# The spread of summed receptance-key products over heads' rows as one rounded-form product

## The edit

The table of zeros and ones is copied by GpSimd into `selr`, twice, one copy on rows 0 to 31 and one on rows 32 to 63, as float32r; it lies over constants that are read for the last time when the couplings are masked. `rks` becomes a float32r tile of 64 rows: VectorE clears it early in the mixer, ScalarE writes the rounded high part on rows 0 to 15, VectorE the low part on rows 32 to 47. The spread is one float32r product over the 64 rows.

```diff
--- before.py
+++ after.py
@@ -105,6 +105,7 @@
         wlo = [at(f"w_lo{i}", [P, BIG * P], F32R) for i in range(2)]
         vec = at("vec", [P, KT, NVEC])
         con = at("con", [P, NCONST])
+        selr = at("selr", [2 * C, P * PAIRS], F32R, start=top[0] - 4 * NCONST + 4 * K_SCAN)
         spare = at("spare", [P, 8])
         cin = at("cin", [P, KT * 2 * SEQS])
         shin = at("shin", [P, KT * SEQS])
@@ -144,7 +145,7 @@
         fac = at("fac", [P, PAIRS, TS], start=o3 + 4 * PAIRS * TS)
         o4 = o3 + 8 * PAIRS * TS
         dend = at("dend", [P, PAIRS, PCHUNKS + SEQS], start=o4)
-        rks = at("rks", [HEADS, T], start=o4 + 4 * PAIRS * (PCHUNKS + SEQS))
+        rks = at("rks", [2 * C, T], F32R, start=o4 + 4 * PAIRS * (PCHUNKS + SEQS))
         one = at("one", [P, C], start=o4 + 4 * PAIRS * (PCHUNKS + SEQS) + 4 * T)
         centre = at("centre", [P, P], start=o4 + 4 * PAIRS * (PCHUNKS + SEQS) + 4 * T + 4 * C)
 
@@ -664,7 +665,10 @@
         bk_scaled = sem("bk_scaled")
         rk_ready = sem("rk_ready")
         rk_sum = sem("rk_sum")
+        rk_hi = sem("rk_hi")
         rk_kept = sem("rk_kept")
+        rk_zeroed = sem("rk_zeroed")
+        sel_split = sem("sel_split")
         z_done = sem("z_done")
         z_ready = sem("z_ready")
         z_stored = sem("z_stored")
@@ -1084,9 +1088,10 @@
 
             def spread_rk(b):
                 pe.wait_ge(rk_kept, 1)
+                pe.wait_ge(sel_split, 2)
                 if b:
                     pe.wait_ge(seq_ready, b)
-                pe.matmul(PS[:, 9 - Q_BANK[b], :NY], con[0:HEADS, K_SELT + P * b:K_SELT + P * b + P], rks[:, 14:],
+                pe.matmul(PS[:, 9 - Q_BANK[b], :NY], selr[:, P * b:P * b + P], rks[:, 14:],
                           start=True, stop=True).then_inc(rk_spread, 1)
 
             gate_group(0)
@@ -1245,7 +1250,8 @@
                 act.activation(bk[:, p, 8:].rearrange("p c h t -> p (c h t)"), PS[:, 3, :(CHUNKS - 8) * HD], ACT.Copy)\
                     .then_inc(kv_turned, 1)
             act.wait_ge(rk_sum, PAIRS)
-            act.activation(rks[:, :], PS[0:HEADS, 0, :T], ACT.Copy).then_inc(rk_kept, 1)
+            act.wait_ge(rk_zeroed, 1)
+            act.activation(rks[0:HEADS, :], PS[0:HEADS, 0, :T], ACT.Copy).then_inc(rk_hi, 1)
             x_hi(XV)
             split(12)
             act.wait_ge(mix_out, G_GROUP + 1)
@@ -1338,6 +1344,9 @@
                 pool.wait_ge(xx_all, k + 1)
                 pool.tensor_tensor(xx[:, k, seqs], shin[:, SEQS * k:SEQS * k + SEQS], hc[:, k, seqs],
                                    ALU.subtract).then_inc(xx_ready, 1)
+            pool.wait_ge(z_ready, 2 * PAIRS)
+            for j in range(2):
+                pool.tensor_copy(selr[C * j:C * j + C, :], con[0:C, K_SELT:K_SELT + P * PAIRS]).then_inc(sel_split, 1)
 
         def inverses(dve, split):
 
@@ -1423,6 +1432,7 @@
             dve.memset(ar[:, 0, :, 0:PAD], 0.0)
             for t in tmp[6:]:
                 dve.memset(t[:, 0:PAD], 0.0)
+            dve.memset(rks[:, :].bitcast(F32), 0.0).then_inc(rk_zeroed, 1)
             link(dve, dve.tensor_scalar(vec[:, :, V_OMKA:V_OMKA + 1], vec[:, :, V_KA:V_KA + 1], -1.0, 1.0,
                                         ALU.mult, ALU.add))
             for k in range(KT):
@@ -1499,6 +1509,10 @@
                 mixed(XV, k)
                 if k >= 3:
                     low(XV, k - 3)
+                if k == 4:
+                    dve.wait_ge(rk_hi, 1)
+                    dve.tensor_tensor(rks[C:C + HEADS, :], PS[0:HEADS, 0, :T], rks[0:HEADS, :].bitcast(F32),
+                                      ALU.subtract).then_inc(rk_kept, 1)
             for k in range(KT - 3, KT):
                 low(XV, k)
             split(12)
```

## The computation

```python
def step(S, inp):
    r_t, d_t, k_t, v_t, kk_t, b_t = inp
    S = (S * d_t[..., None, :]
         + jnp.einsum('bhij,bhj->bhi', S, -kk_t)[..., None] * b_t[..., None, :]
         + v_t[..., :, None] * k_t[..., None, :])
    return S, jnp.einsum('bhij,bhj->bhi', S, r_t)
...
yn = yn * ln_w.astype(f32) + ln_b.astype(f32)
bonus = jnp.sum(r_h * k_h * r_k.astype(f32), axis=-1, keepdims=True) * v_h
o = ((yn + bonus.reshape(bsz, t_len, D_MODEL)) * g.astype(f32)).astype(h.dtype)
return o @ w_o, ...
```

## Baseline

| what | us |
|---|---|
| median of 3 runs | 1454.3 (1453.43 to 1456.56) |
| span of the profiled execution | 1454.7 |
| TensorE products, busy | 1386.0 (95%) |
| VectorE, busy | 857.4 (59%) |
| ScalarE, busy | 584.8 (40%) |
| GpSimd, busy | 14.0 (1%) |

### One profiled run, no edit

One profiled execution on the slowest core, in us unless ns is written; L12 is line 12 of the kernel. 1 busy time (PEld: TensorE's weight loads), 2 busy tenths in 40 slices (PEclk: granted clock), 3 DMA queues, 4 the chain that ended last, 5 costly groups with the idle time before them and its releaser, 6 DMA issues.

```text
span 1454.7 us, 28485 instructions
## 1 busy us (share of the span) xinstructions
PE 1386.0 (95%) x11742; PEld 1347.4 (93%) x11742; DVE 857.4 (59%) x1295; ACT 584.8 (40%) x757; POOL 14.0 (1%) x28
## 2 busy tenths in 40 slices
PE   5999999698699998999999999999999999999997
PEld 5999999587689986899999999999999999999997
DVE  5555544776868366765555455555456867555543
ACT  5333333476344333353333354333333235333332
POOL 0000000300000000000000000000000000000000
PEclk9999999898899899999999999999999999999999
DMA  5444344232125211144443454443444444444342
GB/s 225 144 144 144 118 139 148 87 118 87 61 69 179 65 41 62 60 144 149 148 153 121 141 182 144 144 144 119 156 159 145 145 145 145 145 150 155 127 143 98
DMA packets 44220, 188.98 MB, mean 130 GB/s; under 512 B 15888, under 2 KB 17296, under 8 KB 28016
## 3 DMA queue, kind: packets, MB, share of 16 engines
q1 hardware_dynamic: 44144, 187.89, 37.3%
HBM read 182.65 MB, written 5.22 MB: 129 GB/s over the span
## 4 chain that ended last, share of the span: by engine, by line
PE 90%; DVE 4%; ACT 3%; issue 2%; POOL 1%; DMA 0%; DVEq 0%; ACTq 0%; SPq 0%
PE psum L337 49%; PE psum L369 22%; PE psum L813 4%; PE psum L507 4%; ACT w_hi L246 1%; PE psum L1048 1%; PE psum L839 1%; PE psum L999 1%; PE psum L974 1%; PE psum L885 1%; PE psum L1068 1%; PE psum L1032 1%; PE psum L1017 1%; PE psum L899 1%; PE psum L1081 1%
## 5 line engine op out<-in xcount | busy, mean ns | idle before, releaser
L251 DVE TENSOR_TENSOR w_lo<-w_raw,w_hi 128x2048 fp32r<-128x2048 f32 (+1 forms) x188 | 388.2, 2065 | 235.3 <-ACT w_hi L246 235.0
L337 PE MATMUL psum<-x_hi,w_hi 128*128 128x322 f32 (+2 forms) x1600 | 499.8, 312 | 16.3 <-DVE w_lo L251 16.3
L246 ACT ACTIVATE w_hi<-w_raw 128x2048 fp32r<-128x2048 f32 (+1 forms) x188 | 325.9, 1733 | 449.9 <-PE psum L337 227.2
L337 PE MATMUL psum<-x_hi,w_lo 128*128 128x322 f32 (+2 forms) x1600 | 500.5, 313 | 0.0
L337 PE MATMUL psum<-x_lo,w_hi 128*128 128x322 f32 (+2 forms) x1600 | 500.1, 313 | 0.0
L337 PEld LDWEIGHTS psum<-x_hi,w_hi 128*128 128x128 f32 x1600 | 303.9, 190 | 17.6 <-DVE w_lo L251 17.4
L337 PEld LDWEIGHTS psum<-x_hi,w_lo 128*128 128x128 f32 x1600 | 302.7, 189 | 0.0
L337 PEld LDWEIGHTS psum<-x_lo,w_hi 128*128 128x128 f32 x1600 | 301.8, 189 | 0.3
L369 PE MATMUL psum<-h_hi,w_lo 128*128 128x322 f32 (+2 forms) x704 | 219.8, 312 | 0.0
L369 PE MATMUL psum<-h_lo,w_hi 128*128 128x322 f32 (+2 forms) x704 | 219.2, 311 | 0.0
L369 PE MATMUL psum<-h_hi,w_hi 128*128 128x322 f32 (+2 forms) x704 | 218.8, 311 | 0.0
(11 more groups left out here) (207 smaller groups left out, 1361.0 us busy)
## 6 DMA issues: line engine op xcount, KB each, us to landing
w_raw<-in_gu SPq DMA_DIRECT2D x88, 1024.0 KB, 4.7
w_raw<-in_down SPq DMA_DIRECT2D x64, 704.0 KB, 4.1
w_raw<-in_mix SPq DMA_DIRECT2D x16, 1024.0 KB, 4.7
w_raw<-in_scin SPq DMA_DIRECT2D x12, 1024.0 KB, 4.7
w_raw<-in_wo SPq DMA_DIRECT2D x4, 1024.0 KB, 4.9
w_raw<-in_scout SPq DMA_DIRECT2D x4, 1024.0 KB, 4.7
s<-in_wkv SPq DMA_DIRECT2D x8, 256.0 KB, 3.4
out_wkvs<-s SPq DMA_DIRECT2D x8, 256.0 KB, 2.0
```

Source lines behind the costliest of these rows:

```text
L246: act.activation(whi[par][:, :tiles * P], raw[par][:, :tiles * P], ACT.Copy).then_inc(hi_ready, 1)
L251: dve.tensor_tensor(wlo[par][:, :n], raw[par][:, :n], whi[par][:, :n].bitcast(F32), ALU.subtract).then_inc(lo_ready, 1)
L337: last = pe.matmul(PS[:, banks[j], :n], w[:, (2 * k + j) * P:(2 * k + j + 1) * P], v[:, k, :n], start=(k == 0 and i == 0), stop=(k == KT - ...
```

## Expected

TensorE was taken to bound the chain of eleven state steps. Eight spreads, each shorter by 0.58 us, give 4.6 us and the added work costs nothing: 1454.3 - 4.6 = 1449.7 us, range 1446.5 to 1453.5.

## Timing with the edit

Run time stayed within half a per cent, down by 0.17%.

| | before | after |
|---|---|---|
| median of 14 runs, us | 1454.95 (1452.49 to 1457.22) | 1452.65 (1451.01 to 1454.91) |
| ratio after / before | | 0.9983, 95% interval 0.9976 to 0.9989 |
| span of the profiled execution, us | 1454.7 | 1449.3 |

The kernel became faster by 2.3 us; the interval allows 1.6 to 3.5 us (1454.95 x 0.0011 and x 0.0024). The two profiled executions differ by 5.4 us, more than twice that, so the spans can't be subtracted: the traces have to be compared stage by stage.

A forecast was written before the change was run, and what follows sets the result against it.

The forecast's parts named there:

- Bound and place: Chain of eleven state steps: TensorE itself bounds it, and the spread stands on its path in eight steps, 0.73 us each.
- The size of the gain: Spread in the state steps: falls from 0.73 to about 0.15 us, eight times 0.58, 4.6 us in all.
- The added work: Memset, subtraction of about 0.5 us on VectorE, two GpSimd copies, all outside the chain: nothing given back for them.
- The rival: Chain of state steps: granted clock falls to 0.50, twelve us at half clock cost 6 us, 1455.7 us; slower, chance 0.07.
- the case called likeliest: Whole kernel: faster by over 0.2%, chance 0.75, against 0.18 for within 0.2%.

## Review

### Why the prediction held in its mechanism and missed in one size

**Bound and place.** The prediction said that TensorE bounds the chain of state steps, that the spread stands on its path in eight of the eleven steps, and that what it gives up shortens the chain. That held: the spread's piece of the chain of waits fell by 0.39 us, the wait of VectorE for the products behind it fell by 0.39 us too (2.28 to 1.89), and most steps went from 8.30 to 8.36 us to 7.91 to 7.97. From the first spread to the output projection the chain became 3.1 us shorter (90.4 to 87.3).

**The size of the gain is the step that failed.** The prediction took the spread from 0.73 to 0.15 us with the rounded form, by the price of a product in the output projection, where 60 of them take 8.90 us: 0.58 us in each of eight steps, 4.6 us. The spread measured 0.34. In the projection each product's weight load starts beside the product ahead of it: loads of 0.19 us follow each other every 0.15 us, as the timeline of the kernel before shows:

```profile
595.04 0.19 PEld L507 LDWEIGHTS psum<-o_lo,w_hi 128*128 128x128 f32 x1
595.19 0.19 PEld L507 LDWEIGHTS psum<-o_hi,w_lo 128*128 128x128 f32 x1
595.34 0.19 PEld L507 LDWEIGHTS psum<-o_hi,w_hi 128*128 128x128 f32 x1
```

The spread stands alone behind 32 narrow products, whose own loads are back to back. The changed kernel's timeline of the weight loads around it:

```profile
513.48 0.43 PEld L1085 LDWEIGHTS psum<-uvs,kvm 64*64 64x64 f32 x12
513.98 0.18 PEld L1094 LDWEIGHTS psum<-rks,selr 64*128 64x128 f32 x1
514.32 0.66 PEld L1036 LDWEIGHTS psum<-uv,bk 64*64 64x64 f32 x20 [0.16 <-issue]
```

Its load begins just behind the last narrow load, which ends at 513.91, takes 0.18 us, and the next load begins another 0.16 us later, when the 322 columns are through. Runs that took the sum apart agree: with the product issued twice in a row the second cost 0.14 us; with 160 columns of the 322 the spread took 0.27; with a table of 64 columns, whose load takes 129 ns in place of 183, it took 0.29. So 0.34 is about 0.2 of exposed load and 0.14 to 0.16 of columns. The old form loads a table of the same 128 columns (182 ns), first in the same place, so the new form can't save that part. The kernel before has

```profile
517.38 0.29 PEld L1089 LDWEIGHTS psum<-rks,con 16*128 16x128 f32 x2
518.11 1.01 PEld L1032 LDWEIGHTS psum<-uv,bk 64*64 64x64 f32 x32 [0.44 <-issue]
```

Behind the first load, which ends at 517.56, it is 0.55 us to the next narrow load there, and 0.16 in the changed kernel: what the rounded form saves is columns, 0.39 us of them. The gain was 0.73 - 0.34 = 0.39 us a step, 3.1 us for eight, and not 4.6.

The Trainium skill, "TensorE: Matmul & The Clock Gate", section "LDWEIGHTS (loading the stationary operand)", says that a load's time goes by its columns and that 32 rows take as long as 128. The traces agree that the rows don't count: 16 rows by 128 columns took 182 ns, 64 rows by 128 183. Its figure, columns divided by 1.2 in ns, gives an estimate of 107 ns for 128 columns and 53 for 64; the loads here took 183 and 129, and the measurement decides. The step between the two, 54 ns for 64 columns, does fit the figure. The Trainium skill, "TensorEngine Tiling (Array Packing)", section "Key Properties", says that a change of the tiling mode drains TensorE. No run here shows a price for it: with the spread in the tile shape of its neighbours it lost the 54 ns of the shorter load and no more.

**The added work.** The prediction charged nothing for the memset, the subtraction and the copies on GpSimd. With the old form of the product put back and all of that work kept, the kernel took 1456.06 us against 1456.02 of the kernel before, timed on the same chip (ratio 1.0004, 0.9995 to 1.0013); so it was free as far as this resolves, up to 1.9 us. The memset is 0.34 us of VectorE at 284.6, long ahead of the chain. The traces show where it went. VectorE works there on four mixes (scalar-tensor-tensor operations), the low part of a tile of activations and, later, the low part of the next weights. In the kernel before:

```profile
422.30 1.99 DVE L1387 SCALAR_TENSOR_TENSOR tmp<-xx,vec,hc 128x336 f32<-128x336 f32 x4
425.13 0.51 DVE L1393 TENSOR_TENSOR x_lo<-tmp,x_hi 128x336 fp32r<-128x336 f32 x1 [0.83 <-ACT x_hi L1135]
433.39 2.29 DVE L251 TENSOR_TENSOR w_lo<-w_raw,w_hi 128x2048 fp32r<-128x2048 f32 x1 [1.30 <-ACT w_hi L246]
```

In the changed kernel:

```profile
421.58 3.56 DVE L1396 SCALAR_TENSOR_TENSOR tmp<-xx,vec,hc 128x336 f32<-128x336 f32 x4
425.06 0.49 DVE L1402 TENSOR_TENSOR x_lo<-tmp,x_hi 128x336 fp32r<-128x336 f32 x1
432.67 2.29 DVE L252 TENSOR_TENSOR w_lo<-w_raw,w_hi 128x2048 fp32r<-128x2048 f32 x1 [1.24 <-ACT w_hi L247]
```

While GpSimd copied, the mixes took 3.56 us where they had taken 1.99. VectorE's wait of 0.83 us for ScalarE was used up by that, and the low part came 3.48 us behind the start of the mixes and not 2.83. The delay, and the subtraction of 0.50 us, were made up in VectorE's later waits: the low part of the weights starts 11.09 us behind the mixes in both. TensorE's products ran without a gap from 424 to 440 us in both. Here there were waits to take the added work.

**The rival.** The prediction's way to a slower kernel was a fall of the clock in the chain. It did not come: the granted clock was 1.00 from 490 to 560 us, over the whole of the eight spreads.

**The whole time.** The main cause of the measured outcome is the shorter spread: 0.39 us in each of eight steps, 3.1 us by the chain of waits, inside the 1.6 to 3.5 us that the interval of the whole kernel allows around its 2.3 us. With the old form put back the spread held 0.73 us again and the gain was gone. The range given, 1446.5 to 1453.5 us, holds the 1452.65 near its slow end, by its width and not by the sum. But the case called likeliest, faster by over 0.2%, did not come: the gain is 0.17%. The forecast of 1449.7 us is 2.95 us too low. Of that, 1.5 us is the term that was too large; 0.65 us is the time of the kernel before, taken as 1454.3 us from three runs, where fourteen gave 1454.95; the rest is the 0.8 us between 3.1 and 2.3.

Whether these 0.8 us are anything but scatter stays open; no run resolves it. Scatter of that size has a visible source: the 256 narrow products, part of which run at the fallen clock, took 11.97 us before, 10.30 after, 12.30 with the old form put back, 12.09 with the spread issued twice and 9.82 with 160 columns, though the code up to there is the same in the last four. The short times stand in kernels with a lone rounded spread, with the narrower table too (10.2 us); but if the change itself gave these 1.7 us, the gain would be near 4.8 us, beyond the 3.5 that the interval allows.

### What to carry to other kernels

Price an instruction by a row in which it stands as it will stand: a product in a stream of its kind shows its columns alone, and a lone one among narrow products pays its weight load as well. Where an edit makes a product cheaper, ask which part of its present time the edit can touch; the load stays where the width of the table stays (182 and 183 ns here). And where two profiled executions differ by more than the medians do, read the stage that was changed from its first to its last instruction before subtracting spans.

### What the runs showed of the hardware

Two copies of 32 x 1024 elements on GpSimd (2.56 us together) stretched four scalar-tensor-tensor operations of VectorE that ran beside them from 1.99 to 3.56 us; the two engines are not independent there. And the 256 narrow products ahead of the chain, part of which run at a granted clock of 0.50, took from 9.82 to 12.30 us in profiled executions of the same instructions, a difference of 2.5 us, as much as the change gave.
